# Two fused transformer blocks on one core: TensorE's filling products in block 1 are left out

### What does this kernel compute?

```
mod = silu(c) @ w_ada + b_ada                 # c: (1, 1024), w_ada: (1024, 6144)
sh1, sc1, gt1, sh2, sc2, gt2 = split(mod, 6)
h   = rmsnorm(x, g_pre_mix) * (1 + sc1) + sh1
z   = h @ w_in                                # (256, 3360)
y   = concat(mlstm(z...), sparse_attention(z...)) @ w_out
x   = x + gt1 * rmsnorm(y, g_post_mix)
h2  = rmsnorm(x, g_pre_ffn) * (1 + sc2) + sh2
logits = h2 @ w_router + b_router             # 32 experts, top 4 of each token, softmax over the four
y2  = sum over the chosen experts of gate * expert(h2)
x   = x + gt2 * rmsnorm(y2, g_post_ffn)
```

### What was edited?

All calls of `keep_busy`, and the function itself, are left out. Nothing else is altered: the waits, the other products, their operands and their order are the same.

```diff
@@ -1165,12 +1165,6 @@
-            def keep_busy(bank, n):
-
-                both = cst[:, cat["ident"][0]:cat["ident"][0] + S]
-                for _ in range(n):
-                    mm(bank[:, 0:S], ident, both, start=True, stop=True)
-
@@ -1206,19 +1200,14 @@
             for k in range(FIRST_CHUNKS, CHUNKS - 1):
-                if k >= 5:
-                    keep_busy(pb[7], 3)
                 modulation(k)
             pe.wait_ge(s["params_in"], 16 * N_PARAM)
             tp(pb[4][:, 0:n1], PR1[:], ident[0:n1, 0:n1])
             tp(pb[4][:, n1:n1 + 64], POSR[:], ident[0:64, 0:64]).then_inc(s["params_turned"], 1)
-            keep_busy(pb[7], 2)
             modulation(CHUNKS - 1)
-            keep_busy(pb[7], 2)
             pe.wait_ge(s["const_ready"], 7)
             pe.wait_ge(s["params_ready"], 1)
             first_columns()
-            keep_busy(pb[7], 2)
@@ -1524,7 +1513,6 @@
             route(3).then_inc(s["routed"], 1)
-            keep_busy(pb[3], 2)
             for b in range(4):
```

### Where does the old version spend its time?

The page is one execution under the profiler, slowest core; times in us unless marked ns, Lnnn a source line. Parts: engine busy times, 40 slices in busy tenths (PEclk is TensorE's granted clock), DMA queues, the critical chain, the costliest instruction groups (busy, mean ns, idle before and its releaser), DMA issues.

```text
span 1865.9 us, 29902 instructions
## 1 busy us (share of the span) xinstructions
PE 1817.8 (97%) x11182; PEld 1148.9 (62%) x11183; DVE 696.1 (37%) x1448; ACT 443.8 (24%) x1086; POOL 1041.0 (56%) x646
## 2 busy tenths in 40 slices
PE   7998999999999999999999999999999999999999
PEld 4886743333333333333333333777999998799998
DVE  2847332322332222233232232754524216652431
ACT  1235422221221222122121122244211103421100
POOL 0000077777777777777767775004596640059855
PEclk9999999999999999999999999999999999999999
DMA  9974999999999999999999999531355494225553
GB/s 352 353 270 137 358 400 425 426 428 426 424 428 383 427 425 427 426 427 425 425 427 393 428 424 397 177 119 46 115 180 149 111 280 139 68 92 181 165 135 86
DMA packets 195467, 555.33 MB, mean 298 GB/s; under 512 B 13435, under 2 KB 152078, under 8 KB 161470
## 3 DMA queue, kind: packets, MB, share of 16 engines
q1 hardware_dynamic: 190560, 551.02, 76.6%
q10 hardware_dynamic: 4270, 1.98, 0.4%
q0 software_dynamic: 560, 1.25, 0.2%
HBM read 553.16 MB, written 2.64 MB: 298 GB/s over the span
## 4 chain that ended last, share of the span: by engine, by line
PE 65%; DMA 21%; DVE 4%; POOL 4%; issue 4%; ACT 2%; POOLq 0%; SPq 0%; DVEq 0%
PE bank L2259 23%; DMA ring_and_columns<-in_w_up_dram 17%; PE bank L1665 11%; PE bank L1686 6%; POOL ring_and_columns L1601 4%; PE bank L1234 4%; PE bank L2044 3%; DMA anteroom_last<-in_w_up_dram 2%; PE bank L2173 2%; PE bank L2059 2%; PE bank L2039 2%; PE bank L1639 2%; PE bank L1518 2%; PE bank L1622 1%; PE bank L2169 1%
## 5 line engine op out<-in xcount | busy, mean ns | idle before, releaser
L1601 POOL COPY ring_and_columns<-ring_and_columns 128x2048 f32<-128x2048 f32 x248 | 462.7, 1895 | 234.9 <-PE bank L1665 101.9
L1665 PE MATMUL bank<-ring_and_columns,cst 128*64 128x512 f32 x2176 | 479.8, 596 | 10.2 <-POOL ring_and_columns L1601 8.7
L1665 PEld LDWEIGHTS bank<-ring_and_columns,cst 128*64 128x64 f32 x2176 | 151.5, 137 | 335.3 <-issue 286.8
L2259 PE MATMUL bank<-ring_and_columns 128*128 128x136 f32 (+1 forms) x2576 | 296.9, 277 | 0.0
L2259 PEld LDWEIGHTS bank<-ring_and_columns 128*128 128x128 f32 x2576 | 295.2, 191 | 0.3
L1601 POOL COPY ring_and_columns<-anteroom_last 128x2048 f32<-128x2048 f32 x124 | 231.3, 1893 | 68.7 <-DMA anteroom_last<-in_w_up_dram 32.5
L1686 PE MATMUL bank<-ring_and_columns,pass_work 128*64 128x512 f32 x1088 | 241.0, 595 | 5.5 <-DVE pass_work L1788 5.3
L2436 POOL TENSOR_TENSOR ring_and_columns<-ring_and_columns 128x512 f32<-128x512 f32 (+2 forms) x60 | 83.8, 1397 | 271.9 <-ACT out_stats L2449 112.6
L1686 PEld LDWEIGHTS bank<-ring_and_columns,pass_work 128*64 128x64 f32 x1088 | 77.6, 137 | 147.0 <-issue 141.7
L1779 DVE TENSOR_SCALAR pass_work<-bank 128x512 f32<-128x512 f32 x34 | 23.5, 692 | 338.4 <-PE bank L1665 338.4
L1739 ACT ACTIVATE pass_work<-pass_work 128x512 f32<-128x512 f32 x34 | 21.5, 632 | 471.5 <-DVE pass_work L1779 471.5
(11 more groups left out here) (557 smaller groups left out, 2128.1 us busy)
## 6 DMA issues: line engine op xcount, KB each, us to landing
ring_and_columns<-in_w_up_dram SPq DMA_DIRECT2D x97, 2048.0 KB, 10.6
ring_and_columns<-in_w_down_dram SPq DMA_DIRECT2D x33, 2048.0 KB, 10.6
anteroom_last<-in_w_up_dram SPq DMA_DIRECT2D x31, 2048.0 KB, 10.6
anteroom_last<-in_w_down_dram SPq DMA_DIRECT2D x31, 2048.0 KB, 10.7
ring_and_columns<-in_w_gu_dram SPq DMA_DIRECT2D x44, 1024.0 KB, 6.3
ring_and_columns<-in_w_in_dram SPq DMA_DIRECT2D x33, 1024.0 KB, 12.1
ring_and_columns<-in_w_down_dram SPq DMA_DIRECT2D x32, 704.0 KB, 6.8
ring_and_columns<-in_w_ada_dram SPq DMA_DIRECT2D x8, 2048.0 KB, 14.7
```

What stands on the lines that cost most here:

```text
L1601: pool.tensor_copy(ring[:, k, :], anteroom(j % ANTE)[:, SLOT * half:SLOT * half + SLOT]).then_inc(ante_copied, 1)
L1665: ins = mm(bank[CAP * g:CAP * g + CAP, 0:WIDE], xe[:, k, :], ring[:, k, a:a + WIDE], start=False, stop=(k == CHUNKS - 1))
L2259: ins = mm(pb[bank][:, h * m:h * m + h], w[:, k, P * m:P * m + P], moving[k], start=(first and m == 0 and k == 0), stop=(last and m == ms[ ...
```

### How long did it take before?

| what | before |
|---|---|
| median of three runs | 1867.06 us (1863.55 to 1870.21) |
| the profiled execution | 1867.76 us, of which the span from first to last instruction is 1865.9 us |
| mean granted clock of TensorE over the span | 0.997 |
| TensorE busy | 1817.8 us (97%), 11182 instructions |
| chain that ended last: PE, DMA, DVE, POOL, issue, ACT | 65%, 21%, 4%, 4%, 4%, 2% |
| DMA, mean over the span | 298 GB/s |
| L1172, the filling products | 36 instructions, 22.7 to 222.5 us |

### Did it help?

The edit hardly moved the run time (+0.32%).

The changed kernel took 1871.91 us (median of 20 runs, 1869.05 to 1879.04) against 1866.53 (20 runs, 1863.55 to 1870.52): ratio 1.0032 (1.0029 by the medians alone), 95% interval 1.0024 to 1.0040, so 4.5 to 7.5 us slower. The forecast was 1871.3. The 0.3% named in the prediction lies inside the interval, just under the ratio and just over that of the medians: whether this is "slower by more", which had 0.37, or "within", which had 0.59, is not decided.

The account below looks back on a forecast made before the run. TensorE, with 65% of the chain, was taken to bound the kernel. Fillers' work -0.6, head clock +2.9 and router's chain +1.9 gave +4.2 us: 1872.0 for the profiled execution, median 1871.3, range 1866 to 1876.

Parts of the forecast that it names:

- slower by more: Whole kernel: slower by more than about 0.3% (5.6 us), what a measurement can tell from no change; chance 0.37.
- within: Whole kernel: change stays within about 0.3% (5.6 us), not told from no change; chance 0.59.
- The fillers' own work: Removing it gains 0.6 us in the head (0.5 before slab 7, 0.1 behind), 0 in the router's chain.
- The falls: TensorE's clock drops to 1.2 GHz between 26 and 31 us in the head, 220 and 224 in the router's chain.
- The price in the head: Slab 7 +0.6, `first_columns` +0.3, `w_in` products +2.0, less 0.6 gained: +2.3 us, bounds -0.6 and +4.2.
- The price in the router's chain: Places +0.1, gather +1.2, transposes +0.4, first products of expert 0 +0.2: +1.9 us, bounds -1.5 and +5.2.
- rival 3: Experts: the weight stream sets the pace and absorbs the router's chain delay; 1869.4 us, chance 0.08.
- No fall: Both stretches: slabs alone and transposes alone keep the clock up, only 0.6 us is gained; 1866.5 us, chance 0.13.
- the rule that short gaps are harmless: Trainium skill's rule: only a single long idle gap halves the clock, so the clock stays and 0.6 us is gained.
- Long low clock: Low clock over `first_columns` and 6 us of `w_in` products, and from places into experts; 1874.3 to 1876.5 us, chance 0.27.
- Absorbed: Router's chain delay is taken up by the weight stream for experts 1 and up; 1869.4 us, chance 0.08.
- rival 2: Clock stays low long in head and router's chain, slower beyond doubt; 1874.3 us, at its end 1876.5, chance 0.27.

Follow-up runs that it names:

- The halves alone: Two runs against the kernel before, leaving out only the 12 head fillers (1.0016) or only the 6 in the router's chain (1.0019).
- one-column run: Kernel before with all 18 filling products kept, each with 1 moving column in place of 256: 1.0038, median 1873.94 us.
- nine profiles: Profiles of the kernel before, the changed kernel and the seven follow-up programs, compared for where the clock fell; no time of their own.
- head alone: Kernel before with only the 12 filling products of the head left out, those of the router's chain kept: 1.0016, +3.0 us.
- router's chain alone: Kernel before with only the 6 filling products of the router's chain left out, those of the head kept: 1.0019, +3.5 us.
- more filling: Kernel before with 5 in place of 2 fillers behind the transposes of X1, 1 behind the gather, 3 behind the bias products: 0.9991.
- the delay: Kernel before with 8 filling products on the path between the selection matrix and the gather of expert 0: 1.0018, +3.4 us.
- less in the head: Kernel before with more fillers in the router's chain and fewer before slabs 5, 6, 7 and behind slab 7: 1.0004.
- thin fillers: Kernel before with all 18 filling products at 256 columns, but on 32 rows and 32 columns of the array: 1.0017.

### Why was the prediction right, and where its sizes were off?

*The fillers' own work.* Right: 0.5 us in front of slab 7 (the products start at its landing), nothing in the router's chain.

*The falls.* Right in both places. In the head 26 to 31 was named and 28.4 measured; in the router's chain 220 to 224, measured 226.3, which is 221.5 once the 4.84 us by which the program was late there are taken off. The halves alone, the one-column run and the nine profiles together show that they come from the missing work in the array. The clock was back at 2.4 GHz after 4.5 us of products with `w_in` and 3.8 us of the first expert's, inside the 3 to 6 us named. (The 6 us read at the start are counted from 13.40; the trace has eight slab products at 11.08 already.)

*The price in the head.* Predicted was +2.3; the changed kernel's profile has +3.02. Slab 7 was taken at +0.6 and cost 0.98, because the fall came just as it began; `first_columns` was taken at +0.3 "since no row shows them at 1.2 GHz" and cost 0.97, the full upper bound. The products with `w_in` were taken at +2.0 and cost 2.21. Of these 4.16 us, 1.15 were won back: 0.95 by the earlier start of slab 7 and 0.2 behind it, where the prediction had 0.6.

*The price in the router's chain.* Predicted was +1.9; the same profile has +2.81. The gather was taken at +1.2 on the ground that the fall comes before most of it; it came before all of it, +1.74. The places' products cost 0.26 (0.1), the transposes 0.38 (0.4), the first 32 products 0.44 more than the fall they already had (0.2). The low clock lasted longest here, 13.7 us with three waits in it.

*Were the sizes off?* In this profile yes, nearly all to one side. But they are not the kernel's: the head cost 0.98 us in the profile of head alone and 3.71 in that of one column, the router's chain 1.76 in that of router's chain alone and in that of one column. The sums predicted lie inside what the executions show, and a single profile can't size them better.

*Does it reach the end?* Mostly. The prediction took nothing off; the weight stream took up 0.8 us of 7.65, and 0.3 to 0.6 in the other runs. That is rival 3 at a tenth of its size.

*The rivals.* No fall: fallen, and with it the rule that short gaps are harmless: in front of the fall at 28.4 TensorE stood still for 1.43 and 1.04 us, no longer. Long low clock: its mechanism is what this profile shows in the router's chain, a low clock from the places through the gather into the experts, and nearly what it shows in the head, `first_columns` and 4.5 us of products with `w_in`. It was to decide from 12.4 us of additional low clock on TensorE's path; the 4.16 and 2.82 us that the low clock cost are 14.0 us of it, over the mark. Absorbed: fallen; the DMA share that speaks for it is 0.96 to 1.07 in the rows, not 1.00 to 1.07.

*How much was luck.* The two falls, their places and their reason were foreseen. That the time came out 0.6 us from the forecast, and the change 1.2 (5.4 between the medians, 4.2 forecast), was in part luck: in the profile the low clock cost 7.0 us where the terms had 4.8, and 1.15 us won in the head and 0.8 taken up by the weight stream brought that back to 5.0. The 20 runs, with an interval of 4.5 to 7.5 us, don't tell the forecast, which ended at 5.6, from rival 2.

### What carries over to other kernels?

A filling product that stands wholly in a wait costs nothing, and what it saves is the speed of the work behind it: 18 products of 0.5 us, put almost wholly in waits, saved some 5 us here. It has to work the array: with one column it bought nothing, and on a 16th of the array the clock fell all the same in the one profile there is. And it must end before that which the engine waits for arrives. Before a change of a few us is judged by two profiles, list the stretches in which either of them had less than the full clock.

### What did the runs show of the hardware that was not expected?

The clock falls at different places in different executions of the same code. Of the five profiled programs that are alike up to 215 us or differ there by a few fillers (the kernel before, router's chain alone, more filling, the delay, less in the head), four fell at 117 to 118 us, three of these again at 152, and the kernel before at neither. Such falls go with most of the scatter: over the 20 runs of the changed kernel time and mean granted clock have a correlation of -0.97, from 1869.05 us at 0.993 to 1879.04 at 0.986, about 1.4 us for each thousandth of clock. And a busy TensorE is no guarantee of its clock: in the run with thin fillers it was busy 3.87 of 4 us from 30 to 34 and fell within them, and in that with more filling it was busy 8.00 of 8 us from 110 to 118 and fell at 118.3.
